# The beginning in turns: shift and scale by pairs of units, and both first tiles over two chunks of u at a time

## The chip, the cores and the metric

One NeuronCore of a Trainium2 chip. The metric is the device time of one execution in microseconds, the median of several runs. The kernel is one launch: four layers of a small diffusion backbone, 256 latent and 256 context tokens of width 1024, all in float32.

## What is computed

Each layer modulates a normalised stream, mixes tokens and runs a gated MLP. Only the first step of layer 0 matters here:

```python
s_lat, s_ctx = silu(c), silu(c_ctx)
m_lat = split(s_lat @ mod_w[0] + mod_b[0], 6)      # shift, scale, gate, shift, scale, gate
m_ctx = split(s_ctx @ mod_w[0] + mod_b[0], 6)
u_lat = rmsnorm(x, g[0]) * (1 + m_lat[1]) + m_lat[0]
u_ctx = rmsnorm(ctx, g[0]) * (1 + m_ctx[1]) + m_ctx[0]
q, k, v = split(concat(u_lat, u_ctx) @ a_w_qkv)     # a_w_qkv is 1024 x 1536
```

The matrix mod_w[0] is 1024 x 6144, 24 MB. Its first 1024 columns are the shift and its second 1024 the scale of the first step, so u needs the first 8 MB of it.

## The kernel before

**Weights.** All matrix weights come as tiles of 1 MB (1024 rows by 256 columns) through three raw buffers: SP issues the load (`raw`), ScalarE rounds the tile to its high part (`hi`, w_hi), VectorE subtracts to the low part (`lo`, w_lo), and TensorE (`tile`) makes three matmuls for each of 8 chunks of the inner dimension and each of 2 column blocks: high weights by high u, high weights by low u, low weights by high u (lines 635 to 637).

**Shift and scale.** For layer 0 the modulation matrix comes in 24 *units* of 256 columns, 1 MB each (`unit` on SP, slots `MG`). TensorE multiplies a unit by silu(c) and silu(c_ctx) (`unit_rows`, line 601, 8 matmuls that the trace shows as 16 passes), ScalarE copies the rows (`unit_row`, line 1142), and TensorE turns them into columns (`unit_cols`, line 613, shown as 4 passes). A unit's rows wait until ScalarE has copied those of the unit before. Units 0 to 3 are the shift and units 4 to 7 the scale; two chunks of 128 channels come with each unit. Units 0 to 3 lie in the memory that u takes later, the others elsewhere.

**u.** `u_turns` (line 689) turns 128 x 128 blocks of x and ctx with a diagonal of inverse norms, so that chunk c of stream v stands with its channels on partitions. Behind shift and scale (`finish_mod`, VectorE, line 1410), ScalarE makes the high part of each chunk (`u_his`, line 1099) and VectorE the low part in two steps, a difference and a sum (`u_los`, lines 1467 and 1475).

**Order.** It is written out by hand. Each engine runs its own list and waits on counters. At the start TensorE turns the latent stream's u, then takes units 0 to 7 as they land; VectorE finishes shift and scale once, when all eight are there; `first_tiles` then runs tile 0 and tile 1 over the latent half (256 columns of tokens each) while u is being made, turns the context stream's u in between, and runs both over the context half. Then tiles 2 to 5 follow over all 512 tokens; units 8 to 23 are multiplied between their steps. SP issues in this order: x and ctx (2 MB), units 0 to 3, raw tile 0, units 4 and 5, raw tile 1, units 6 and 7, the rotary table, units 8 to 10, raw tile 2, and then raw tile 3 when tile 0 is done.

Tile 2 writes the banks of tile 0, so it waits until ScalarE has evacuated that (`evac` in `attention_in`, lines 1212 and 1214). ScalarE's list there is hi(2), evacuate tile 0, hi(3), evacuate tile 1, then a root and the copied rows of unit 8.

Of the kernel before, what the change touches and what calls it, by code (L numbers as in the profile page):

```python
# [15 lines left out]
F32 = mybir.dt.float32  # L16
F32R = mybir.dt.float32r
ALU = mybir.AluOpType
# [3 lines left out]
P = 128  # L22
D = 1024
# [154 lines left out]
def build(nc, a, out):  # L178

    es = ExitStack()  # L180
    with es:
# [92 lines left out]

        MG = [place(f"mod_unit{s}", [P, KT, TW], at=U_AT + 8 * D * s) for s in range(4)]
        MG += region(*((f"mod_unit{s}", [P, KT, TW], 8 * D * (s - 4)) for s in range(4, 8)))
# [34 lines left out]
        uh_ready, u_ready = sem("uh_ready"), sem("u_ready")  # L311
        group_in = [sem(f"group_in{g}") for g in range(len(MG))]
        group_done, group_rows, group_cols = sem("group_done"), sem("group_rows"), sem("group_cols")
# [112 lines left out]
        def mods_final(k):  # L426

            return 1 if k == 0 else k // 2 + 2

# [28 lines left out]
        def u_part(k, v, c):  # L458

            return u_ready, U0[k] + KT * v + c + 1  # L460


        def unit_slot(r):

            return (r, 16) if r < 8 else (8 + (r - 8) % 3, 16 * ((r - 8) // 3 + 1))
# [33 lines left out]
        def _(sp):  # L499
# [22 lines left out]
            def unit(r):  # L522

                if r >= 11:
                    sp.wait_ge(group_done, r - 2)
                s = unit_slot(r)[0]
                sp.dma_start(MG[s][:, :, :], a["mod_w"][0, :, r * TW:(r + 1) * TW].rearrange(
                    "(k p) n -> p k n", p=P)).then_inc(group_in[s], 16)
# [12 lines left out]
            raw(2)  # L541
            for n in range(NT):
# [17 lines left out]
        def _(pe):  # L560
            mm = nc.tensor.matmul

            def reduce_mod(k):

                layer, r = divmod(k, 2 * MB)
                if r % 4 != 3:
                    return
                u = r // 4
                if u == 0:
                    pe.wait_ge(mod_final, layer + 1)  # L570
# [14 lines left out]
            def turn_gates(i):  # L585

                pe.wait_ge(mod_final, i + 2)
                nc.tensor.transpose(modp[0:4 * KT, 2 * P:3 * P], gate[:, :, :, :].rearrange("p v j c -> p (v j c)"),
                                    ident).then_inc(gr_turned, 1)
# [15 lines left out]
            def unit_cols():  # L605
# [5 lines left out]
                for cc in range(2):  # L611
                    c = 2 * r + cc
                    last = mm(modp[:, c:c + NMOD * KT + 1:NMOD * KT], MROW[:, r % 2, cc * P:(cc + 1) * P], pick,
                              start=True, stop=True)
# [381 lines left out]
            for i in range(DEPTH):  # L996
# [12 lines left out]
                else:  # L1009
                    first_tiles(n0, q0, 2 * i, (N, TOK))  # L1010
                    issued = 0 if KIND[i] == 2 else 3 if i == 0 else 4
# [32 lines left out]
        def _(act):  # L1044
# [316 lines left out]
        def _(dve):  # L1361
# [18 lines left out]
            def mod(k):  # L1380
# [5 lines left out]
                for j in range(2):  # L1386
                    for v in range(2):
# [4 lines left out]
                        else:  # L1392
                            dve.wait_ge(mod_step, 4 * (k - MOD0) + 2 * j + v - 1)
                            stt(acc, MR[:, k % 2, j, :], S2[:, s:s + 1], acc, ALU.mult, ALU.add).then_inc(mod_step, 1)  # L1394

            def finish_mod(i, part):

# [14 lines left out]
                for v in range(2):  # L1412
                    g = [col("norm_g", (4 * i + n) * KT, KT) for n in range(4)]
                    m = [modv[:, v, j * KT:(j + 1) * KT] for j in range(NMOD)]
                    if c0 == 0:
                        ins = stt(coef[:, v, 0, :], m[1], 1.0, g[0], ALU.add, ALU.mult)
                    if c1 == W:
# [3 lines left out]
                ins.then_inc(mod_final, 1)  # L1421
                dve.wait_ge(mod_final, i + 2 if i else part + 1)

# [533 lines left out]
```

## Time and profile before

| | us |
|---|---|
| median of 3 runs | 2297.76 (2295.22 to 2300.26) |
| the profiled execution | 2295.72 |
| its span, first to last instruction | 2293.9 |
| TensorE busy | 2174.6 (95%) |
| VectorE / ScalarE busy | 1439.0 (63%) / 884.2 (39%) |
| mean granted TensorE clock over the span | 0.978 |

The span is what the profiler saw of instructions; some 2 us of the execution's time lie around it. A busy TensorE may be running at either of its two clock levels, which the profile shows as the granted clock: 1.00 is 2.4 GHz and 0.50 is 1.2 GHz.

### The profile page before, as it was taken

The numbers are of one execution on the slowest core, as the hardware profiler recorded it, in microseconds if no ns is written. First come the engines' busy times: TensorE is split into PE (matmuls) and PEld (weight loads), VectorE is DVE, ScalarE is ACT, GpSimd is POOL, SyncE is SP. The second block draws the span as 40 slices with busy tenths as digits, with TensorE's granted clock in tenths as the row PEclk, the third lists the DMA queues.
The fourth block names the chain that finished last, engine by engine and source line by source line (L and its number), as shares of the span: only waits on it lengthen the run. The fifth ranks groups of instructions, "written<-read, shape, count | busy, mean of one in ns | idle before, by whom it ended". The sixth has DMA issues, their size and how long they took to land.

```text
span 2293.9 us, 28787 instructions
## 1 busy us (share of the span) xinstructions
PE 2174.6 (95%) x11688; PEld 1769.2 (77%) x11688; DVE 1439.0 (63%) x2212; ACT 884.2 (39%) x1329; POOL 215.9 (9%) x253
## 2 busy tenths in 40 slices
PE   5999999999999988899999999998999999998998
PEld 3877788888787755788888786477888878868996
DVE  2426657877756533657877755866687776655553
ACT  3327443332244411343332243845333223455543
POOL 0000001110010015001110001100111100100110
PEclk7999999999999999999999999999999999999999
DMA  9460324546532210324546522022355563304554
GB/s 308 140 209 19 129 91 158 165 148 211 201 117 92 83 37 0 138 90 158 165 148 210 202 88 79 2 101 74 129 171 165 175 205 111 115 29 147 179 188 139
DMA packets 224745, 304.98 MB, mean 133 GB/s; under 512 B 6738, under 2 KB 153243, under 8 KB 224486
## 3 DMA queue, kind: packets, MB, share of 16 engines
q1 hardware_dynamic: 220541, 290.11, 38.3%
q0 software_dynamic: 3664, 12.87, 1.8%
q8 instruction: 93, 1.52, 0.3%
q14 instruction: 38, 0.31, 0.0%
q10 hardware_dynamic: 409, 0.16, 0.0%
HBM read 302.00 MB, written 1.11 MB: 132 GB/s over the span
## 4 chain that ended last, share of the span: by engine, by line
PE 77%; DVE 11%; ACT 5%; DMA 4%; issue 2%; SPq 1%; POOL 0%; DVEq 0%; ACTq 0%; POOLq 0%
PE lo L635 16%; PE lo L637 16%; PE lo L636 16%; PE lo L701 4%; PE lo L702 4%; PE lo L703 4%; DVE w_lo L1377 2%; ACT w_hi L1053 2%; PE hi L701 2%; PE lo L969 2%; PE hi L703 2%; PE hi L702 2%; DMA w_raw<-in_ffn_w_down 1%; PE hi L982 1%; DVE mod_acc L1394 1%
## 5 line engine op out<-in xcount | busy, mean ns | idle before, releaser
L635 PE MATMUL lo<-u_hi,w_hi 128*128 128x512 f32 (+1 forms) x2072 | 736.1, 355 | 9.0 <-DVE w_lo L1377 3.8
L636 PE MATMUL lo<-u_lo,w_hi 128*128 128x512 f32 (+1 forms) x2072 | 722.7, 349 | 0.0
L637 PE MATMUL lo<-u_hi,w_lo 128*128 128x512 f32 (+1 forms) x2072 | 722.1, 349 | 0.0
L1377 DVE TENSOR_TENSOR w_lo<-w_raw,w_hi 128x2048 fp32r<-128x2048 f32 (+1 forms) x182 | 406.7, 2235 | 359.4 <-ACT w_hi L1053 358.4
L1053 ACT ACTIVATE w_hi<-w_raw 128x2048 fp32r<-128x2048 f32 (+1 forms) x182 | 339.7, 1867 | 472.4 <-DMA w_raw<-in_ffn_w_down 263.8
L635 PEld LDWEIGHTS lo<-u_hi,w_hi 128*128 128x128 f32 x2072 | 394.4, 190 | 73.5 <-issue 19.4
L637 PEld LDWEIGHTS lo<-u_hi,w_lo 128*128 128x128 f32 x2072 | 394.2, 190 | 50.4
L636 PEld LDWEIGHTS lo<-u_lo,w_hi 128*128 128x128 f32 x2072 | 394.6, 190 | 49.6 <-issue 1.2
L1394 DVE SCALAR_TENSOR_TENSOR mod_acc<-mod_raw,silu_c,mod_acc 128x512 f32<-128x512 f32 x504 | 395.0, 848 | 5.9 <-DMA mod_raw<-in_mod_w 5.8
L1897 POOL TENSOR_TENSOR mid_lo<-conv,mid_hi 128x512 fp32r<-128x512 f32 (+1 forms) x88 | 117.8, 1358 | 1073.4 <-ACT mid_hi L1356 1073.4
L701 PE MATMUL lo<-w_hi,mid_hi 128*128 128x512 f32 x374 | 147.0, 393 | 3.0 <-DVE u_raw L1439 2.3
L702 PE MATMUL lo<-w_lo,mid_hi 128*128 128x512 f32 x374 | 145.7, 390 | 0.0
L703 PE MATMUL lo<-w_hi,mid_lo 128*128 128x512 f32 x374 | 145.6, 389 | 0.0
L1345 ACT ACTIVATE conv<-lo,par 128x512 f32<-128x512 f32 (+1 forms) x88 | 58.8, 719 | 149.9 <-PE lo L637 149.9
L1356 ACT ACTIVATE mid_hi<-conv 128x512 fp32r<-128x512 f32 (+1 forms) x88 | 46.6, 576 | 162.7 <-DVE conv L1775 162.7
L1761 DVE SCALAR_TENSOR_TENSOR conv<-lo,par,conv 128x510 f32<-128x510 f32 (+1 forms) x88 | 56.3, 680 | 67.1 <-ACT conv L1345 67.1
L701 PEld LDWEIGHTS lo<-w_hi,mid_hi 128*128 128x128 f32 x374 | 70.2, 188 | 20.6 <-issue 4.7
L703 PEld LDWEIGHTS lo<-w_hi,mid_lo 128*128 128x128 f32 x374 | 70.2, 188 | 14.8
L702 PEld LDWEIGHTS lo<-w_lo,mid_hi 128*128 128x128 f32 x374 | 70.2, 188 | 14.1
L1350 ACT ACTIVATE conv<-conv 128x512 f32<-128x512 f32 (+1 forms) x88 | 50.7, 579 | 71.5 <-DVE conv L1766 70.8
L870 PE MATMUL lo<-ident,probs 128*128 128x128 f32 x352 | 57.6, 288 | 12.9 <-DVE probs L1605 12.2
L1775 DVE TENSOR_TENSOR conv<-conv,lo 128x512 f32<-128x512 f32 (+1 forms) x88 | 50.5, 615 | 30.5 <-PE lo L637 30.4
(296 smaller groups left out, 2689.9 us busy)
## 6 DMA issues: line engine op xcount, KB each, us to landing
w_raw<-in_ffn_w_up SPq DMA_DIRECT2D x88, 1024.0 KB, 5.0
mod_raw<-in_mod_w SPq DMA_DIRECT2D x144, 512.0 KB, 3.9
w_raw<-in_ffn_w_down SPq DMA_DIRECT2D x40, 1024.0 KB, 5.0
mod_unit<-in_mod_w SPq DMA_DIRECT2D x24, 1024.0 KB, 6.8
w_raw<-in_a_w_qkv SPq DMA_DIRECT2D x12, 1024.0 KB, 5.5
w_raw<-in_b_w_in SPq DMA_DIRECT2D x12, 1024.0 KB, 5.0
w_raw<-in_a_w_out SPq DMA_DIRECT2D x8, 1024.0 KB, 5.0
w_raw<-in_ffn_w_down SPq DMA_DIRECT2D x8, 512.0 KB, 3.6
```

Of the source, the lines that this page charges most:

```text
L635: mm(o, h3[:, k, c], x, start=(first and k == 0), stop=False)
L636: mm(o, h3[:, k, c], y, start=False, stop=False)
L637: ins = mm(o, l3[:, k, c], x, start=False, stop=(last and k == nr - 1))
L701: mm(o, X[:, kt + j, s], h3[:, j, :], start=first, stop=False)
L702: mm(o, X[:, kt + j, s], l3[:, j, :], start=False, stop=False)
L703: return mm(o, Y[:, kt + j, s], h3[:, j, :], start=False, stop=last)
L870: last = nc.tensor.transpose(t_bank(i, x)[:, at * P:(at + 1) * P], p[:, src:src + P], ident)
L1053: f(WH[:, n % 3, 0:words], RAW[:, n % 3, 0:words], ACT.Copy).then_inc(hi_ready, 1)
L1345: f(CV[:, m, 0:N], bank[2 * ((q0 + 2 * s) % 2) + m][:, 0:N], ACT.Identity, scale=col("ffn_conv_w", (3 * i + 1) * FM + c), bias=col("ffn_co ...
L1377: tt(WL[:, n % 3, 0:words], RAW[:, n % 3, 0:words], WH[:, n % 3, 0:words].bitcast(F32), ALU.subtract).then_inc(lo_ready, 1)
L1394: stt(acc, MR[:, k % 2, j, :], S2[:, s:s + 1], acc, ALU.mult, ALU.add).then_inc(mod_step, 1)
L1897: tt(ML[:, c, 0:N], CV[:, c % 2, 0:N], MH[:, c, 0:N].bitcast(F32), ALU.subtract).then_inc(ml_ready, 1)
```

## The change

The eight units are loaded in pairs, one of the shift and one of the scale, which belong to the same two chunks: columns 0 and 4, 1 and 5, 2 and 6, 3 and 7 (`UNIT_COLS`). They go to other slots (4 to 10, and slot 4 a second time for the eighth), since u's memory is now written while units still come. Raw tile 0 is loaded ahead of the first unit, raw tile 1 ahead of the third, raw tile 2 ahead of the seventh.

With each pair p, VectorE finishes shift and scale of chunks 2p and 2p+1 (`start_mod`), TensorE turns those two chunks of both streams (`start_turns`, into three banks in rotation), ScalarE and VectorE make their high and low parts (`start_los`), and TensorE runs tile 0 and tile 1 over these two chunks and all 512 tokens (`start_tiles`): 24 matmuls of 512 columns. The matmuls of a chunk wait for both streams' pieces. The old `u_turns`, `u_his`, `u_los` and `first_tiles` are no longer called for this step. Later steps are the same but for counter values. Core of the diff:

```diff
+        UNIT_COLS = [0, 4, 1, 5, 2, 6, 3, 7] + list(range(8, MB))
@@ SP
-                if r >= 11:
-                    sp.wait_ge(group_done, r - 2)
+                if r >= 7:
+                    sp.wait_ge(group_done, 1 if r == 7 else r - 3 if r < 11 else r - 2)
             for r in range(8):
+                if r in (0, 2, 6):
+                    raw((0, 1, 1, 2)[r // 2])
                 unit(r)
-                if r in (3, 5):
-                    raw(r // 2 - 1)
...
-            raw(2)
@@ TensorE
-            u_turns(0, 0, range(KT))
             pe.wait_ge(silu_ready, 1)
-            for r in range(8):
-                unit_rows(r)
-                unit_cols()
+            def start_turns(p):
+                for v in range(2):
+                    if p == 0:
+                        pe.wait_ge(diag_ready, 2 * v + 2)
+                    if 2 * p + v >= 3:
+                        pe.wait_ge(u_ready, 2 * (2 * p + v - 2))
+                    for c in (2 * p, 2 * p + 1):
+                        for e in range(2):
...
+                        last.then_inc(u_turned, 1)
+            def start_tiles():
+                for p in range(4):
+                    for r in (2 * p, 2 * p + 1):
+                        unit_rows(r)
+                        unit_cols()
+                    start_turns(p)
+                    for n in range(2):
+                        if p == 0:
+                            pe.wait_ge(lo_ready, n + 1)
...
+                        for k in (2 * p, 2 * p + 1):
+                            if n == 0:
+                                pe.wait_ge(*u_part(0, 1, k))
+                            for m in range(2):
...
+                                mm(o, h3[:, k, c], UH[:, k, :], start=(k == 0), stop=False)
+                                mm(o, h3[:, k, c], UL[:, k, :], start=False, stop=False)
+                                last = mm(o, l3[:, k, c], UH[:, k, :], start=False, stop=(k == KT - 1))
+                        if p == 3:
+                            last.then_inc(tile_done, 1)
@@ ScalarE
-            for r in range(8):
-                unit_row(r)
-                if r in (3, 5):
-                    hi(r // 2 - 1)
-            u_his(0, 0)
-            u_his(0, 1)
+            hi(0)
+            for p in range(4):
+                unit_row(2 * p)
+                unit_row(2 * p + 1)
+                if p == 0:
+                    hi(1)
+                act.wait_ge(mod_final, p + 1)
+                for v in range(2):
+                    act.wait_ge(u_turned, 4 * p + 2 * v + 2)
+                    for c in (2 * p, 2 * p + 1):
...
@@ VectorE
             lo(0)
-            lo(1)
-            finish_mod(0, 0)
-            u_los(0, 0)
-            u_los(0, 1)
+            for p in range(4):
+                start_mod(p)
+                if p == 0:
+                    lo(1)
+                start_los(p)
```

What stands on TensorE at the start, before (modp with mod_unit are a unit's rows, modp with mod_rows its columns, the others with conv and h are turns of u):

```order
L689 MATMUL stat<-conv,h 128x128 x4
L689 MATMUL hi<-conv,h 128x128 x4
L689 MATMUL lo<-conv,h 128x128 x4
L689 MATMUL hi<-conv,h 128x128 x4
L601 MATMUL modp<-mod_unit_111,silu_c 32x256 x8
L613 MATMUL modp<-ident,mod_rows 128x2 x2
L601 MATMUL modp<-mod_unit_112,silu_c 32x256 x8
L613 MATMUL modp<-ident,mod_rows 128x2 x2
L601 MATMUL modp<-mod_unit_113,silu_c 32x256 x8
L613 MATMUL modp<-ident,mod_rows 128x2 x2
```

And at the same place now:

```order
L608 MATMUL modp<-mod_unit_111,silu_c 32x256 x8
L620 MATMUL modp<-ident,mod_rows 128x2 x2
L608 MATMUL modp<-mod_unit_112,silu_c 32x256 x8
L620 MATMUL modp<-ident,mod_rows 128x2 x2
L798 MATMUL stat<-conv,h 128x128 x4
L798 MATMUL hi<-conv,h 128x128 x4
L818 MATMUL lo<-u_hi,w_hi 128x512
L819 MATMUL lo<-u_lo,w_hi 128x512
L820 MATMUL lo<-u_hi,w_lo 128x512
```

The turns have moved behind the first two units, and the first tile's matmuls, which stood behind all eight units, follow these turns; the third unit's rows (mod_unit_113) come 24 matmuls later.

What stands on ScalarE before, from the first copied rows to the first part of u:

```order
L1142 ACTIVATE mod_rows<-modp 128x256 x4
L1053 ACTIVATE w_hi<-w_raw 128x2048
L1142 ACTIVATE mod_rows<-modp 128x256 x2
L1053 ACTIVATE w_hi<-w_raw 128x2048
L1142 ACTIVATE mod_rows<-modp 128x256 x2
L1099 ACTIVATE u_hi<-stat,modv,coef 128x256 x2
```

And now:

```order
L1096 ACTIVATE w_hi<-w_raw 128x2048
L1185 ACTIVATE mod_rows<-modp 128x256 x2
L1096 ACTIVATE w_hi<-w_raw 128x2048
L1207 ACTIVATE u_hi<-stat,modv,coef 128x256 x2
L1207 ACTIVATE u_hi<-hi,modv,coef 128x256 x2
L1185 ACTIVATE mod_rows<-modp 128x256 x2
L1207 ACTIVATE u_hi<-hi,modv,coef 128x256 x2
L1207 ACTIVATE u_hi<-stat,modv,coef 128x256 x2
L1185 ACTIVATE mod_rows<-modp 128x256 x2
```

Two copies and four pieces of u now alternate; the high part of raw tile 1 stands between the first pair's copies and its pieces of u.

## Rows read from the trace of the kernel before

**Rows 1.** The page: span, and TensorE's busy time, share and instructions

```profile
span 2293.9 us, 28787 instructions
PE 2174.6 (95%) x11688; PEld 1769.2 (77%) x11688; DVE 1439.0 (63%) x2212; ACT 884.2 (39%) x1329; POOL 215.9 (9%) x253
```

**Rows 2.** Windows: length, busy us (instructions) by engine, granted clock, DMA share, GB/s

```profile
20.00:30.00 10.00, 7.64 (x91) 4.77 (x90) 0.00 (x0) 2.54 (x5) 0.00 (x0) 0.99 1.10 348
30.00:40.00 10.00, 5.83 (x40) 3.04 (x40) 2.29 (x1) 2.79 (x4) 0.00 (x0) 0.50 1.10 348
```

**Rows 3.** Timeline, TensorE: start, duration, [idle before, releaser]; units 0, 1, 4, 5

```profile
21.14 1.07 PE L601 MATMUL modp<-mod_unit,silu_c 128*32 128x256 f32 x16
...
23.25 1.07 PE L601 MATMUL modp<-mod_unit,silu_c 128*32 128x256 f32 x16
...
32.77 1.93 PE L601 MATMUL modp<-mod_unit,silu_c 128*32 128x256 f32 x16 [3.12 <-DMA mod_unit<-in_mod_w]
...
36.16 1.93 PE L601 MATMUL modp<-mod_unit,silu_c 128*32 128x256 f32 x16
```

**Rows 4.** Timeline, ScalarE and VectorE: high and low part of raw tile 1

```profile
38.77 1.91 ACT L1053 ACTIVATE w_hi<-w_raw 128x2048 fp32r<-128x2048 f32 x1 [0.23 <-DMA w_raw<-in_a_w_qkv]
...
40.71 2.29 DVE L1377 TENSOR_TENSOR w_lo<-w_raw,w_hi 128x2048 fp32r<-128x2048 f32 x1 [7.59 <-ACT w_hi L1053]
```

**Rows 5.** Timeline: unit 7's columns, the first pieces of u, the first matmul

```profile
47.64 1.01 PE L613 MATMUL modp<-ident,mod_rows 128*128 128x2 f32 x4 [0.50 <-ACT mod_rows L1142]
...
50.40 0.88 DVE L1467 SCALAR_TENSOR_TENSOR u_raw<-stat,coef,u_hi 128x256 f32<-128x256 f32 x2 [1.17 <-ACT u_hi L1099]
...
51.19 0.34 DVE L1475 TENSOR_SCALAR u_lo<-u_raw,modv 128x256 fp32r<-128x256 f32 x1
...
51.68 0.55 PE L635 MATMUL lo<-u_hi,w_hi 128*128 128x256 f32 x1 [3.03 <-DVE u_lo L1475]
...
51.84 0.34 DVE L1475 TENSOR_SCALAR u_lo<-u_raw,modv 128x256 fp32r<-128x256 f32 x1
```

**Rows 6.** Timeline, TensorE: matmuls 2 and 25 of tile 0; tile 2's first and sixth

```profile
52.03 0.42 PE L636 MATMUL lo<-u_lo,w_hi 128*128 128x256 f32 x1
...
56.94 0.36 PE L635 MATMUL lo<-u_hi,w_hi 128*128 128x256 f32 x1
...
80.72 0.40 PE L635 MATMUL lo<-u_hi,w_hi 128*128 128x512 f32 x1
...
81.89 0.40 PE L637 MATMUL lo<-u_hi,w_lo 128*128 128x512 f32 x1
```

**Rows 7.** Timeline, TensorE: eight passes of u's turns, early and late

```profile
15.44 2.05 PE L689 MATMUL stat<-conv,h 128*128 128x128 f32 x8 [6.21 <-DVE conv L1459]
...
59.88 1.05 PE L689 MATMUL stat<-conv,h 128*128 128x128 f32 x8
```

**Rows 8.** Windows, TensorE alone: two later gaps and what follows them

```profile
166.90:170.10 3.20, 0.00 (x0) 0.94 0.60 234
170.20:173.00 2.80, 2.80 (x13) 0.50 0.00 0
173.30:176.00 2.70, 2.44 (x9) 1.00 0.02 6
...
688.70:691.50 2.80, 0.00 (x0) 1.00 0.77 247
692.00:695.30 3.30, 3.30 (x8) 0.50 0.15 49
```

**Rows 9.** Timeline, ScalarE: tile 0's evacuation, first and last; high part of raw 3

```profile
75.17 0.60 ACT L1212 ACTIVATE squares<-lo 128x512 f32<-128x512 f32 x1 [6.52 <-PE lo L637]
...
76.70 0.70 ACT L1214 ACTIVATE qkv<-lo,par 128x512 f32<-128x512 f32 x1
80.06 1.92 ACT L1053 ACTIVATE w_hi<-w_raw 128x2048 fp32r<-128x2048 f32 x1 [2.65 <-DMA w_raw<-in_a_w_qkv]
```

**Rows 10.** Chain of waits in order of time: unit 8's columns in tile 2

```profile
90.21 0.34 PE modp L613 x4
```

More of the change, by code:

```diff
@@ L273, in build @@
                             ("x1v_tok", [P, 2, 2, 512], None), ("idft", [P, 4, SEQ], None))
-        MG = [place(f"mod_unit{s}", [P, KT, TW], at=U_AT + 8 * D * s) for s in range(4)]
+        MG = [None] * 4
         MG += region(*((f"mod_unit{s}", [P, KT, TW], 8 * D * (s - 4)) for s in range(4, 8)))
@@ L311, in build @@
         uh_ready, u_ready = sem("uh_ready"), sem("u_ready")
-        group_in = [sem(f"group_in{g}") for g in range(len(MG))]
+        group_in = [None] * 4 + [sem(f"group_in{g}") for g in range(4, len(MG))]
         group_done, group_rows, group_cols = sem("group_done"), sem("group_rows"), sem("group_cols")
@@ L426, in mods_final, with start_slot @@
         def mods_final(k):
-            return 1 if k == 0 else k // 2 + 2
+            return k // 2 + 5
+        def start_slot(p, v):
+            return bank[(4, 6, 7)[(2 * p + v) % 3]]
         def u_slot(v, c):
@@ L777, in _ @@
             pe.wait_ge(par_ready, 2)
-            u_turns(0, 0, range(KT))
             pe.wait_ge(silu_ready, 1)
-            for r in range(8):
-                unit_rows(r)
-                unit_cols()
+            def start_turns(p):
[6 more added lines that the diff above has]
+                        for e in range(2):
+                            b = 2 * v + e
+                            at = (c % 2) * SEQ + e * P
+                            last = mm(start_slot(p, v)[:, at:at + P], H[:, b, c * P:(c + 1) * P], DIAG[:, b, :],
+                                      start=True, stop=True)
+                        last.then_inc(u_turned, 1)
[8 more added lines that the diff above has]
+                            pe.wait_ge(lo_ready, n + 1)
+                        h3, l3 = [W[:, n, :].rearrange("p (k n) -> p k n", n=TW) for W in (WH, WL)]
+                        for k in (2 * p, 2 * p + 1):
+                            if n == 0:
+                                pe.wait_ge(*u_part(0, 1, k))
+                            for m in range(2):
+                                o, c = bank[2 * n + m], slice(m * P, (m + 1) * P)
+                                mm(o, h3[:, k, c], UH[:, k, :], start=(k == 0), stop=False)
[3 more added lines that the diff above has]
+                            last.then_inc(tile_done, 1)
+            start_tiles()
             def turn_q(i, j):
@@ L1009, in _ @@
                 else:
-                    first_tiles(n0, q0, 2 * i, (N, TOK))
+                    if i > 0:
+                        first_tiles(n0, q0, 2 * i, (N, TOK))
                     issued = 0 if KIND[i] == 2 else 3 if i == 0 else 4
@@ L1153, in _ @@
                 h_root(0, b)
-            for r in range(8):
-                unit_row(r)
-                if r in (3, 5):
-                    hi(r // 2 - 1)
-            u_his(0, 0)
-            u_his(0, 1)
+            hi(0)
[8 more added lines that the diff above has]
+                    for c in (2 * p, 2 * p + 1):
+                        f(UH[:, c, v * SEQ:(v + 1) * SEQ], start_slot(p, v)[:, (c % 2) * SEQ:(c % 2 + 1) * SEQ], ACT.Identity,
+                          scale=coef[:, v, 0, c:c + 1], bias=modv[:, v, c:c + 1]).then_inc(uh_ready, 1)
             def exps(i, x):
@@ L1394, in mod, with start_mod, start_los, difference @@
                             stt(acc, MR[:, k % 2, j, :], S2[:, s:s + 1], acc, ALU.mult, ALU.add).then_inc(mod_step, 1)
+            def start_mod(p):
+                dve.wait_ge(group_cols, 2 * p + 2)
+                c = slice(2 * p, 2 * p + 2)
+                for v in range(2):
+                    dst, src = [x.rearrange("p (j c) -> p j c", c=KT)[:, 0:2, c] for x in
+                                (modv[:, v, :], modp[:, v * NMOD * KT:(v + 1) * NMOD * KT])]
+                    ins = tt(dst, src, col("mod_b", 0, 2 * KT).rearrange("p (j c) -> p j c", c=KT)[:, :, c], ALU.add)
+                link(ins)
+                for v in range(2):
+                    ins = stt(coef[:, v, 0, c], modv[:, v, KT + 2 * p:KT + 2 * p + 2], 1.0, col("norm_g", 2 * p, 2), ALU.add, ALU.mult)
+                ins.then_inc(mod_final, 1)
+                dve.wait_ge(mod_final, p + 1)
+            def start_los(p):
+                def difference(v, c):
+                    dve.wait_ge(uh_ready, 4 * p + 2 * v + 2)
+                    s = slice(v * SEQ, (v + 1) * SEQ)
+                    stt(ULF[:, c, s], start_slot(p, v)[:, (c % 2) * SEQ:(c % 2 + 1) * SEQ], coef[:, v, 0, c:c + 1],
+                        UH[:, c, s].bitcast(F32), ALU.mult, ALU.subtract).then_inc(u_diff, 1)
+                parts = [(v, c) for v in range(2) for c in (2 * p, 2 * p + 1)]
+                difference(*parts[0])
+                for x, (v, c) in enumerate(parts):
+                    if x + 1 < 4:
+                        difference(*parts[x + 1])
+                    dve.wait_ge(u_diff, 4 * p + x + 1)
+                    s = slice(v * SEQ, (v + 1) * SEQ)
+                    ts(UL[:, c, s], ULF[:, c, s], modv[:, v, c:c + 1], None, ALU.add).then_inc(u_ready, 1)
             def finish_mod(i, part):
@@ L1414, in finish_mod @@
                     m = [modv[:, v, j * KT:(j + 1) * KT] for j in range(NMOD)]
[L1415 to L1416 removed]
+                    if i:
+                        stt(coef[:, v, 0, :], m[1], 1.0, g[0], ALU.add, ALU.mult)
                     if c1 == W:
```

17 lines of the change are left out of this document (10 added, 7 removed).

## The prediction

> **What bounds the kernel now.** I read the page first: TensorE is busy for 95% of a span of 2293.9 us [rows 1], so only a stretch in which TensorE idles or runs at the lower clock can give time back. The change touches the first 81 us, up to the first matmul of the third projection tile at 80.72 us [rows 6]; behind that its instructions stand as before, one for one. So the sum is one number: when does that matmul (call the moment X) start in the new order?
>
> The windows show what happens before X. From 20 to 30 us the 16 DMA engines move 348 GB/s and TensorE computes for 7.6 us of 10; from 30 to 40 us the stream is as full, TensorE computes 5.8 us, and the granted clock is 0.50, the lower level of 1.2 GHz [rows 2]. This stretch is bound by the weight stream. It can be dated from the waits: TensorE waits for unit 4 until 32.77 us, ScalarE for the raw tile 1 until 38.77 us [rows 3, 4]. Unit 4 is the 8th megabyte behind the two of x and ctx counted in, raw tile 1 the 10th: 3.0 us each. Only then, with all eight units in, come shift and scale, u, and a dense run of TensorE from 51.68 us [rows 5] to X. The idea that the diff follows is plain: fill the waits of the stream with the 29 us of first-tile work that now follow it.
>
> **The stream in the new order.** One step of 3.0 us per megabyte, counted back from 38.77 for the 10th: raw 0 at 17.8, unit 0 at 20.8, unit 1 at 23.8, raw 1 at 26.8, units 2 to 5 at 29.8 to 38.8, raw 2 at 41.8, units 6 and 7 at 44.8 and 47.8. The last unit is 3.0 us later than before, because raw 2 is moved ahead of it. That 3.0 us would count only if TensorE were waiting for unit 7; below it isn't. Unit 7 waits on SP for unit 0's slot, which is free once unit 0's rows are through, some 20 us ahead. Units 8 to 10 now wait for slots until the third and fourth pair; they are wanted after X, and they stand ahead of raw 3, which itself waits for tile 0, so nobody waits for them.
>
> **The first pair.** In the new order TensorE has nothing to do from 9.2 us until unit 0 lands. Before, it idled for 6.21 us from there, and the first turns of u then took 2.05 us for eight passes against 1.05 when fast [rows 7]; so I take the low speed. A unit (its rows, ScalarE's copy, its columns) then takes 36.16 - 32.77 = 3.4 us, against 23.25 - 21.14 = 2.1 us fast [rows 3]. Units 0 and 1: 20.8 + 2 x 3.4 = 27.6. ScalarE next has hi(1), which waits for raw 1 (26.8) and takes 1.9; VectorE then has lo(1), 2.3 [rows 4], ahead of the first difference: 26.8 + 1.9 + 2.3 = 31.0. Without these the difference would start 50.40 - 48.65 = 1.75 us behind the end of the columns (47.64 + 1.01) [rows 5], at 29.35: so the placing of lo(1) costs 1.65 us, once. From the first difference to the first matmul it is 51.68 - 50.40 = 1.28 us where one finished chunk is enough [rows 5]; the new matmul spans both streams and waits for the third piece, two steps of 51.84 - 51.19 = 0.65 later: 2.6 us. First matmul at 33.6.
>
> A pair is 24 matmuls of 512 columns. Fast, one is (81.89 - 80.72)/5 = 0.234 us; slow, twice the (56.94 - 52.03)/23 = 0.213 us of a 256-column one, 0.43 [rows 6]. After the slow units of the old order the clock stayed low from the first matmul at 51.68 to about 57, where a matmul's duration begins to fall (0.42, then 0.36 us), 5.4 us; with the same here 12.6 matmuls run slow and 11.4 fast: 5.4 + 2.7 = 8.1. Bounds: 5.6 (all fast) and 10.2 (all slow). The first pair ends at 41.7.
>
> **Each further pair.** By 41.7 units 2 to 5 have landed, so nothing waits for the stream any more, and what counts is the order on TensorE. It can start the next pair's rows only when the last pair's matmuls are through, and its own matmuls only when rows, columns, shift and scale, ScalarE's four u_hi and VectorE's pieces are through. That is a serial loop:
> two units, 2 x 2.1 = 4.2;
> columns to first difference 1.75 and difference to first matmul 2.6, together 4.35, of which the eight turns fill 1.05 [rows 7] and 3.3 us are idle;
> 24 matmuls, T.
> The old order pays the 4.35 once (as 3.03, with one chunk) and the new one four times.
>
> For T the clock decides. The trace has gaps like this one: TensorE idles from 166.9 to 170.1 and the clock stands at 0.50 in the next 2.8 us and at 1.00 from 173.3; it idles from 688.7 to 691.5 and the next 3.3 us stand at 0.50 [rows 8]. So 3.3 us of each burst run at half speed: 7.7 matmuls, and 16.3 at 0.234 us, T = 3.3 + 3.8 = 7.1. Bounds are 5.6 (no fall) and 8.7 (low for twice as long: 15.8 slow, 8.2 fast). I take 7.1, from the gaps nearest in length.
>
> The Trainium skill speaks against this cut of the work: TensorE: Matmul & The Clock Gate, section HAM oscillation — how this bites in real kernels, tells of matmul bursts that each end in a wait and each start again at the lower clock, and advises to gather them. By that rule no later burst keeps the T of 5.6, and X does not fall to 84.2; by the rows it is 88.7. The two gaps agree with the rule.
>
> **The sum.** X = 41.7 + 3 x (4.2 + 4.35 + 7.1) = 41.7 + 47.0 = 88.7, against 80.72: 8.0 us later. As a balance: the units cost less (two slow and six fast, 19.4, against four and four, 22), the waits for the stream (3.1 us before unit 4 is one) and the second set of turns inside the tiles go, but four waits of 4.35 stand where one of 3.03 stood, and the clock falls in front of each burst.
>
> Behind X I put nothing. The third tile needs tile 0 evacuated: before, that runs from 75.17 to 76.70 + 0.70 [rows 9], 2.3 us behind tile 0's end; now the cover is tile 1's last 12 matmuls, 12 x 0.234 = 2.8, so 0.5 is left. If that cover failed it would cost some tenths. The raw tile 3 is asked for when tile 0 ends, and hi(3) began 4.9 us after ScalarE saw that (80.06) [rows 9]. Tile 0 now ends 2.8 ahead of X instead of 5.5, so hi(3), the evacuation of tile 1 and the first copied rows of unit 8 come nearly 3 us later against TensorE: hi(3) from X + 2.2, evacuation and root to X + 7. TensorE asks for the copied rows in the third tile's fourth step, by the old trace 90.21 - 80.72 = 9.5 us behind X [rows 6, 10]. So 2 us of cover are left; a raw tile that lands 3 us later would cost 1 us.
>
> **Rivals.** (1) *Slower, about +8 us*: the serial loop as above, 0.66 for the T around 7.1 and its neighbours up to 8.7 (X = 93.5, +12.8).
> (2) *No measurable change*: the clock does not fall in the three later gaps. T = 5.6, X = 84.2, +3.4; with a fast first pair too, +0.9. For it: the clock falls only with the end of a gap or behind it, its mean inside the first gap is still 0.94 [rows 8], so a gap may pass without a fall. Against: after both gaps shown, 3.3 and 2.9 us long, it fell. 0.16.
> (3) *Clearly slower, +18*: the clock stays low through the units too, as it did from 30 us on [rows 2]. A pair is then 2 x 3.4 + 4.35 + 8.1 = 19.2, X = 99.4, 2316. For it: units between waits did not lift the clock then. Against: each pair now has seven dense us, and after the turns of u the units at 21.14 and 23.25 ran fast [rows 3]. 0.14.
> (4) *Faster*: the matmuls do fit in the stream's waits. Then only the last pair follows unit 7: 47.8 + 2.1 + 4.35 + 5.6 = 60, X 21 us earlier, 2277. It decides if TensorE has three pairs done by 44.8. By the loop it has one done at 41.7 and the second at 57.4; even with every burst fast the third ends at 70. 0.04, with any gain behind X that I don't see.
>
> **Numbers.** The profiled execution took 2295.72 us, of which the span is 2293.9; the median of the three runs is 2297.76, 2.0 us above it. The sum gives 2303.7 for the former, and 2305.8 for the median, which I forecast as 2306. The range takes in T = 5.6 at the low end (+3.4, 2301) and T = 8.7 (2310.6) at the high one, with the runs' spread of 2.5 us to either side: 2299.5 to 2313. A measurement can tell about 0.2%, 4.6 us, from no change. Slower by more: cases 1 and 3 and a little of 2, 0.81. Within: 0.15. Faster: 0.04.
>
> **What would show it.** In the new profile: the first 512-column matmul near 33.6 us; gaps of about 3.3 us of TensorE ahead of each later burst, their releaser VectorE's u_lo; no wait for mod_unit after unit 1; the clock at 0.50 at the start of each burst; 24 matmuls in about 7 us; the third tile from 88.7 us. I am wrong if a burst starts before its pair's columns are 4 us old, if the gaps don't lower the clock, or if the third tile stalls on tile 0's or tile 1's evacuation.

## The result, and the profile after

| | before | changed |
|---|---|---|
| median, us | 2297.87 (2295.22 to 2300.26, 4 runs) | 2310.48 (2307.66 to 2313.01, 4 runs) |
| ratio, 95% interval | | 1.0058 [1.0041, 1.0076] |
| profiled execution / span, us | 2295.72 / 2293.9 | 2307.66 / 2305.6 |
| X, the third tile's first matmul, us | 80.72 | 87.36 |

The kernel became 12.6 us slower; 8 were forecast. A second measurement of the same kernel gave +11.3 (below). The page of the changed kernel, first section, answers to [rows 1]:

```profile
span 2305.6 us, 28609 instructions
PE 2174.0 (94%) x11592; PEld 1764.0 (77%) x11592; DVE 1439.8 (62%) x2224; ACT 884.4 (38%) x1329; POOL 216.8 (9%) x253
```

TensorE is busy for as long as before (2174.0 against 2174.6 us), and the span is 11.7 us longer, so in the balance the added time is idle. Busy time holds time at the lower clock too: what the new bursts lose to it is balanced in this sum by steps that now run faster, as the rows of the later units do (1.93 us for a unit before [rows 3], 1.07 now). The waits of TensorE in its first 90 us, changed kernel (engine, reading what, what released it: total us, count, longest):

```profile
PE lo L818 <- DVE u_lo L1474: 11.1, 4, 2.8
PE modp L608 <- DMA mod_unit<-in_mod_w: 10.6, 1, 10.6
...
```

One wait for a unit is left, the very first. The 3.12 us before unit 4 [rows 3] are gone, so the change does what it says. In their place stand four waits for VectorE's u_lo, one ahead of each burst, 11.1 us in all. The timeline of TensorE, changed kernel (start, duration, what, [idle before, releaser]): the first pair's rows and turns, then for each burst its first matmul (L818) and the first rows that follow it (L608), and X (L642).

```profile
19.82 1.94 PE L608 MATMUL modp<-mod_unit,silu_c 128*32 128x256 f32 x16 [10.55 <-DMA mod_unit<-in_mod_w]
...
26.50 2.06 PE L798 MATMUL stat<-conv,h 128*128 128x128 f32 x8
...
28.34 1.91 PE L798 MATMUL hi<-conv,h 128*128 128x128 f32 x8
32.90 0.47 PE L818 MATMUL lo<-u_hi,w_hi 128*128 128x512 f32 x1 [2.64 <-DVE u_lo L1474]
...
40.15 1.07 PE L608 MATMUL modp<-mod_unit,silu_c 128*32 128x256 f32 x16
...
43.83 0.61 PE L620 MATMUL modp<-ident,mod_rows 128*128 128x2 f32 x4 [0.50 <-ACT mod_rows L1185]
44.30 1.14 PE L798 MATMUL hi<-conv,h 128*128 128x128 f32 x8
45.27 1.06 PE L798 MATMUL stat<-conv,h 128*128 128x128 f32 x8
49.16 0.50 PE L818 MATMUL lo<-u_hi,w_hi 128*128 128x512 f32 x1 [2.84 <-DVE u_lo L1474]
...
54.84 1.07 PE L608 MATMUL modp<-mod_unit,silu_c 128*32 128x256 f32 x16
...
63.86 0.50 PE L818 MATMUL lo<-u_hi,w_hi 128*128 128x512 f32 x1 [2.83 <-DVE u_lo L1474]
...
71.12 1.07 PE L608 MATMUL modp<-mod_unit,silu_c 128*32 128x256 f32 x16
...
80.14 0.50 PE L818 MATMUL lo<-u_hi,w_hi 128*128 128x512 f32 x1 [2.83 <-DVE u_lo L1474]
...
87.36 0.39 PE L642 MATMUL lo<-u_hi,w_hi 128*128 128x512 f32 x1
```

This is the serial loop. From one burst's first matmul to the next it takes 16.3, 14.7 and 16.3 us (49.16 - 32.90, and so on); the bursts themselves take 7.2, 5.7, 7.3 and 7.2. Two units take 4.15 (40.15 to 44.30). From the end of the columns (43.83 + 0.61) to the first matmul it is 4.7, of which the eight turns fill 1.9. ScalarE and VectorE, changed kernel, show what stands in these 4.7: the first two high parts, which wait for the turns, and the first difference, which waits for them.

```profile
45.53 1.02 ACT L1207 ACTIVATE u_hi<-hi,modv,coef 128x256 fp32r<-128x256 f32 x2 [1.76 <-PE hi L798]
```

```profile
46.66 0.88 DVE L1464 SCALAR_TENSOR_TENSOR u_raw<-hi,coef,u_hi 128x256 f32<-128x256 f32 x2 [1.70 <-ACT u_hi L1207]
```

The first difference comes 2.2 us behind the columns (46.66 - 44.44), and the first matmul 2.5 behind that.

The windows of TensorE alone, changed kernel, show the three later gaps and what follows them (length, busy us (instructions), granted clock, DMA share, GB/s):

```profile
46.40:49.10 2.70, 0.00 (x0) 1.00 0.04 14
49.20:52.60 3.40, 3.40 (x15) 1.00 0.00 0
61.10:63.80 2.70, 0.00 (x0) 1.00 0.90 295
63.90:67.20 3.30, 3.30 (x9) 0.60 0.02 7
77.30:80.10 2.80, 0.01 (x1) 1.00 0.01 4
80.20:83.50 3.30, 3.30 (x11) 0.71 0.00 0
```

Two of three gaps are followed by a mean clock of 0.60 and 0.71, as the gaps of [rows 8] were by 0.50. In the gaps themselves it reads 1.00. The burst at 49.16 kept 1.00, and it is the one of 5.7 us.

### The profile page after: what moved, and what is told of

It reads as the page before. It is cut to its first block, busy times and chain, and to the rows that moved or that the text cites. A ratio compares the mean times of both kernels' runs of the same rounds, so it can differ in the third digit from the quotient of the medians.

```text
span 2305.6 us, 28609 instructions
## 1 busy us (share of the span) xinstructions
PE 2174.0 (94%) x11592; PEld 1764.0 (77%) x11592; DVE 1439.8 (62%) x2224; ACT 884.4 (38%) x1329; POOL 216.8 (9%) x253
## 4 chain that ended last, share of the span: by engine, by line
PE 78%; DVE 11%; ACT 5%; DMA 3%; issue 2%; POOL 0%; SPq 0%; DVEq 0%; ACTq 0%; POOLq 0%
PE lo L642 16%; PE lo L643 16%; PE lo L644 15%; PE lo L708 4%; PE lo L710 4%; PE lo L709 3%; DVE w_lo L1426 2%; ACT w_hi L1096 2%; PE hi L708 2%; PE lo L1011 2%; PE hi L710 2%; PE hi L709 2%; DMA w_raw<-in_ffn_w_down 1%; PE hi L1024 1%; PE modp L608 1%
## 5 line engine op out<-in xcount | busy, mean ns | idle before, releaser
L642 PE MATMUL lo<-u_hi,w_hi 128*128 128x512 f32 (+1 forms) x2008 | 715.9, 357 | 4.6 <-DVE w_lo L1426 3.8
L643 PE MATMUL lo<-u_lo,w_hi 128*128 128x512 f32 (+1 forms) x2008 | 703.5, 350 | 0.0
L644 PE MATMUL lo<-u_hi,w_lo 128*128 128x512 f32 (+1 forms) x2008 | 703.2, 350 | 0.0
L642 PEld LDWEIGHTS lo<-u_hi,w_hi 128*128 128x128 f32 x2008 | 381.0, 190 | 69.0 <-issue 16.2
L644 PEld LDWEIGHTS lo<-u_hi,w_lo 128*128 128x128 f32 x2008 | 380.8, 190 | 50.0
L643 PEld LDWEIGHTS lo<-u_lo,w_hi 128*128 128x128 f32 x2008 | 381.0, 190 | 49.4 <-issue 1.2
L912 PEld LDWEIGHTS lo<-ident,probs 128*128 128x128 f32 x352 | 40.4, 145 | 37.6 <-DVE probs L1686 26.7
```

The lines of the kernel that those rows point to most:

```text
L642: mm(o, h3[:, k, c], x, start=(first and k == 0), stop=False)
L643: mm(o, h3[:, k, c], y, start=False, stop=False)
L644: ins = mm(o, l3[:, k, c], x, start=False, stop=(last and k == nr - 1))
L912: last = nc.tensor.transpose(t_bank(i, x)[:, at * P:(at + 1) * P], p[:, src:src + P], ident)
```

## The experiments

Two theories were set against each other. The first: the loss is the delay of X, made of TensorE's four waits for u and of the lower clock that follows them. The second: X's delay is mostly covered later, and the loss comes from what stands behind X. All ratios are against the kernel before in runs beside it; its median was 2297.97, 2294.93 and 2297.99 us in the three sets. The second set (`old_again`, `old_third`, `lo_behind`, `ahead2`) ran on another chip than the other two, so across sets ratios are compared.

| run | median, us | ratio, 95% | X, us |
|---|---|---|---|
| again | 2309.25 | 1.0049 [1.0031, 1.0068] | 91.03 |
| ahead | 2292.83 | 0.9981 [0.9967, 0.9994] | 71.32 |
| filled | 2303.03 | 1.0018 [1.0007, 1.0029] | 82.27 |
| late | 2304.32 | 1.0024 [1.0013, 1.0035] | 85.30 |
| old_again | 2295.37 | 1.0004 [0.9995, 1.0012] | 80.32 |
| old_third | 2294.74, one run | | 79.31 |
| lo_behind | 2309.13, one run | | 90.24 |
| ahead2 | 2287.74 | 0.9969 [0.9957, 0.9981] | 71.09 |
| gates_last | 2308.86 | 1.0043 [1.0031, 1.0056] | 89.73 |
| old_pad | 2298.66 | 1.0003 [0.9993, 1.0014] | 79.13 |
| ahead2_gates | 2288.40 | 0.9955 [0.9943, 0.9967] | 68.22 |

**The changed kernel once more, and the one before twice more** (no edit).

> The changed kernel once more, nothing edited. In its first profile the third projection tile starts at 87.36 us, 6.6 us later than before, but the whole is 12 us longer; the other 5 us come in at two places far behind, near 930 us (a 1 MB weight tile lands 3 us later beside a load of gate rows) and near 1300 us. Theory (serial loop, and chance meetings of transfers later on): the third tile again near 87.4 us, within 1 us, while the later losses move to other places or sizes. Rival (the later losses belong to the change): the same 3 us at the same weight tile again, and 5 us in all behind 88 us. Time by either: 2306 to 2312.

> The kernel before once more, nothing edited. All four kernels run so far, the shifted kernel before among them, lose about 3 us at one place near 930 us, where a 1 MB weight tile waits beside the load of gate rows; in the one profile of the kernel before the gate rows started 5 us behind the tile and it lost nothing. Theory (chance meeting, and that profile was a lucky one): this profile shows the 3 us as well, tile landing 8 us behind its issue, and a span of 2296 to 2299. Rival (the old start avoids the meeting): the tile lands in 5 us again.

> The kernel before a third time, for a further profile. Theory (chance): the gate rows start 1 to 3 us behind the issue of the weight tile near 921 us in one at least of this and the last profile. Rival (the old start avoids it): 5 us behind in both.

The kernel before has X at 80.72, 80.32 and 79.31, mean 80.1. The changed one has it at 87.36 and now 91.03, and in two later runs whose edits leave the loop alone at 90.24 and 89.73: mean 89.6, 9.5 us later. For `again`, X was expected within 1 us of 87.4, and that was missed. Why X scatters in the changed kernel is seen in the timeline and windows of TensorE in this second profile: pair 3's turns, and the clock over the turns of pair 1 and of pair 3:

```profile
77.65 1.94 PE L798 MATMUL stat<-conv,h 128*128 128x128 f32 x8
79.38 1.92 PE L798 MATMUL hi<-conv,h 128*128 128x128 f32 x8
```

```profile
43.60:47.30 3.70, 3.70 (x18) 0.54 0.76 244
...
77.60:81.20 3.60, 3.60 (x18) 0.53 0.46 161
```

Here the clock fell a second time in a pair, over the turns, which took 3.65 us instead of 1.9; the loops of these two pairs took 17.6 us instead of 16.3. In the units ahead of these turns TensorE idles only for the 0.5 us ahead of each columns step. These two falls, and the 1.6 us that one burst of the first profile saved, make up the 3.7 us between the two X, less the 0.6 by which the first matmul came earlier here. Of the twelve later bursts of these four profiles, eleven fell to the lower clock, some 0.5 to 1.4 us behind their start (mean clock 0.57 to 0.71 over the 3.3 us behind the gap).

**The next pair's units and turns ahead of this pair's matmuls.** The work is the same; only TensorE's order differs, so that u is made while a burst runs.

```diff
-                for p in range(4):
+                def start_units(p):
+                    if p:
+                        pe.wait_ge(mod_final, p)
                     for r in (2 * p, 2 * p + 1):
                         unit_rows(r)
                         unit_cols()
                     start_turns(p)
+                start_units(0)
+                for p in range(4):
+                    if p < 3:
+                        start_units(p + 1)
                     for n in range(2):
```

> The changed kernel with one edit on TensorE: the next pair's units and turns stand ahead of this pair's matmuls, so that shift, scale and the pieces of u of pair p+1 are made while TensorE runs pair p. Nothing is left out. Theory (the four serial waits of 2.6 to 2.8 us and the slow bursts behind them are the loss): the waits for u go, first matmul some 4 to 6 us later than in the changed kernel, the later bursts in a dense row at 5.7 us, third tile at 71 to 74 us, against 87.4 and 80.7: 2285 to 2295. Rival (the cost is in the cut into pairs itself, smaller VectorE steps, more matmuls' starts, another order of loads): the third tile stays at 84 us or later and the time at 2303 or above.

Measured: 2292.83, 16.4 us less than the changed kernel beside it and 4 to 5 less than the kernel before. X in the timeline of TensorE:

```profile
71.32 0.39 PE L642 MATMUL lo<-u_hi,w_hi 128*128 128x512 f32 x1
```

The waits of TensorE from 10 to 72 us, and its windows:

```profile
PE modp L608 <- DMA mod_unit<-in_mod_w: 9.8, 1, 9.8
```

```profile
29.50:35.50 6.00, 4.99 (x57) 1.00 1.11 350
35.50:40.90 5.40, 5.40 (x27) 1.00 1.09 347
...
56.90:60.60 3.70, 3.70 (x19) 0.54 0.44 155
60.30:71.30 11.00, 11.00 (x50) 1.00 0.13 36
```

The wait for u is gone, the clock is at 1.00 in the bursts shown, and X comes at 71.32, 18 us ahead of the changed kernel's mean. Over the last pair's turns (56.90 to 60.60) the clock fell here too, to 0.54, and they took 3.7 us instead of 1.9, though no burst ahead of them had waited. So the loading in pairs is no harm in itself; the order on TensorE, which let each burst follow its own pair's turns at once, is what cost the time.

**The gap filled with idle work.** Ten matmuls of 128 x 128 into a bank that nobody reads then, behind each pair's turns. The waits stay, TensorE is busy in them.

```diff
                     start_turns(p)
+                    for x in range(10):
+                        mm(start_slot(p, 2)[:, 0:P], H[:, 0, 0:P], DIAG[:, 0, :], start=True, stop=True)
```

> The changed kernel with ten extra matmuls of 128 x 128 on a free bank in each of the four waits of TensorE for u, about 2.5 us of work that nobody reads. The order and the waits stay. Theory (the clock falls behind the gap, and that costs 1.5 us in each burst of 7.2 instead of 5.7 us): three bursts fall to 5.7 us, the third tile starts near 83 us instead of 87.4, and the time is 4 to 5 us below the changed kernel's. Rival (the bursts are slow for another reason, as the units' low activity): bursts stay at 7.2 us, third tile at 87 to 88, time unchanged.

Measured: 6.2 us faster than the changed kernel, with the same order and more work; X 82.27. Its timeline at pair 1, and its windows over the fill and the burst behind it:

```profile
44.28 2.40 PE L810 MATMUL hi<-conv,h 128*128 128x128 f32 x20
47.28 0.50 PE L820 MATMUL lo<-u_hi,w_hi 128*128 128x512 f32 x1 [0.60 <-DVE u_lo L1476]
```

```profile
44.30:47.20 2.90, 2.38 (x22) 1.00 0.70 227
47.30:50.60 3.30, 3.30 (x14) 1.00 0.00 0
```

All bursts now take 5.6 to 5.7 us. This tells the two halves of the loss apart: the lower clock is some 6 us of it, in the time as in X (89.6 - 82.3 = 7), and the waits alone keep the kernel 4 to 5 us slower than before, though X is only 2.2 us late.

**A delay of X alone.** The kernel before, with 25 extra matmuls between the first two tiles and the third.

```diff
                     first_tiles(n0, q0, 2 * i, (N, TOK))
+                    if i == 0:
+                        for x in range(25):
+                            mm(modp[:, P:2 * P], H[:, 0, 0:P], DIAG[:, 0, :], start=True, stop=True)
```

> The kernel before with 25 extra matmuls of 128 x 128 between the first two tiles and the third, that nobody reads: the third tile is shifted by 25 x 0.26 = 6.5 us with no other change. Theory (what stands behind the third tile costs the same wherever it begins): the time rises by 6 to 7 us over the kernel before, 2304 to 2305. Rival (any shift of that size costs 5 us more behind it, or the difference lies there): it rises by 11 to 12, 2309 to 2310.

The timeline of TensorE in this run:

```profile
79.80 5.75 PE L1013 MATMUL modp<-conv,h 128*128 128x128 f32 x50
...
85.30 0.48 PE L635 MATMUL lo<-u_hi,w_hi 128*128 128x512 f32 x1
```

X moved by 5.2 us against the mean of 80.1 (the extra work itself holds it from 79.80 to 85.30, 5.5 us), and the time by 6.35 (2304.32 - 2297.97); the ratio gives 5.5, with an interval of 3.0 to 8.0. So a delay of X is paid in full within the noise: 730 us on, at tile 57 in the table below, it is still 6.1. The second theory falls in its main part. Between the 9.5 us of X and the 11.3 and 12.6 us of the time, 2 to 3 us are left. The times alone don't show that these are real, since 9.5 lies within both intervals (7.1 to 15.6 and 9.4 to 17.5 us); in the profiles more does come in behind X.

**lo(1) behind the first pair's pieces.**

```diff
                 start_mod(p)
+                start_los(p)
                 if p == 0:
                     lo(1)
-                start_los(p)
```

> The changed kernel with VectorE's lo(1) behind the first pair's pieces of u instead of ahead of them. The prediction priced its place at 1.65 us of the first pair. Theory by the new trace (ScalarE's second stream, which waits for the slow turns, ends at 31.3 us, and lo(1) at 30.0 is hidden under it): first matmul 3.1 us behind the first pair's last turns' end, as before within 0.3. Rival (the price of the prediction): first matmul 1.3 to 1.7 us earlier.

The timeline of TensorE's first matmul and, ahead of it, ScalarE's second stream:

```profile
30.50 1.02 ACT L1207 ACTIVATE u_hi<-hi,modv,coef 128x256 fp32r<-128x256 f32 x2 [0.63 <-PE hi L798]
...
33.10 0.77 PE L818 MATMUL lo<-u_hi,w_hi 128*128 128x512 f32 x1 [2.64 <-DVE u_lo L1474]
```

No gain: the first matmul stands 2.64 us behind the turns' end (30.46), as in the changed kernel, where it is 32.90 - 30.25 = 2.65. What comes last there is the context stream's turns at half speed, for which ScalarE's second stream waits. The placing of lo(1) costs nothing.

**Behind X: where the rest goes.** To follow the loss through the program I took, in each profile, the start of VectorE's low-part step for weight tile n and its distance from the mean of the three profiles of the kernel before:

| tile (that mean, us) | 5 (124) | 57 (814) | 60 (948) | 97 (1374) | 181 (2276) |
|---|---|---|---|---|---|
| before, old_again, old_third | -0.8 to 0.6 | -1.9 to 1.1 | -1.7 to 1.1 | -1.7 to 1.1 | -0.9 to 0.9 |
| changed | 7.4 | 8.1 | 11.4 | 15.1 | 12.6 |
| again | 11.2 | 11.7 | 15.0 | 17.2 | 15.2 |
| late | 5.3 | 6.1 | 9.4 | 9.7 | 10.8 |
| ahead | -8.5 | -6.5 | -3.1 | 0.8 | -0.3 |
| ahead2 | -9.1 | -7.7 | -4.2 | -3.6 | -7.8 |

Between tiles 57 and 60 each of these edited kernels loses 3.3 to 3.5 us, and the unedited one nothing. Further steps stand between tiles 60 and 97 (3.7 us in the changed kernel and 3.9 in `ahead`, 0.3 in `late`), and in the changed kernel 2 to 2.5 us are gone again by the last tile; no run takes these by themselves. The place of the first step is layer 1's output projection. SP asks there for a raw tile, and POOL, which has stored the gate rows to a scratch buffer, asks for them back. For each kernel stand here, first, the timeline of SP, POOL and ScalarE there, and below it the row on the tile from the view of DMA issues (count, size, us from issue to landing). The kernel before:

```profile
921.71 0.37 SPq L512 DMA_DIRECT2D w_raw<-in_b_w_out  x1
922.44 1.08 POOL L1796 DMA_DIRECT2D gate_hyena<-gates_scratch  x2 [4.41 <-DMA gates_scratch<-gate_rows]
926.74 1.92 ACT L1053 ACTIVATE w_hi<-w_raw 128x2048 fp32r<-128x2048 f32 x1 [10.29 <-DMA w_raw<-in_b_w_out]
```

```profile
w_raw<-in_b_w_out SPq DMA_DIRECT2D x1, 1024.0 KB, 5.0
```

The changed kernel:

```profile
928.46 1.08 POOL L1877 DMA_DIRECT2D gate_hyena<-gates_scratch  x2 [3.20 <-DMA gates_scratch<-gate_rows]
928.92 0.37 SPq L519 DMA_DIRECT2D w_raw<-in_b_w_out  x1
936.99 1.92 ACT L1096 ACTIVATE w_hi<-w_raw 128x2048 fp32r<-128x2048 f32 x1 [13.34 <-DMA w_raw<-in_b_w_out]
```

```profile
w_raw<-in_b_w_out SPq DMA_DIRECT2D x1, 1024.0 KB, 8.1
```

Before, the tile is issued 0.73 us ahead of the gates and lands in 5.0 us; now the gates are issued 0.46 us ahead and the tile takes 8.1. What turned the order is the store to scratch, which POOL waits for 4.41 us before and 3.20 now. For `old_again` and `old_third` a late tile was expected in one at least, as a matter of chance. That was missed: in both the tile is issued ahead of the gates, by 1.0 and 1.2 us, and lands in 4.9. In `again` it is issued 0.35 us behind them and lands in 8.3, so in the profiles the step goes with the program and is no chance of one run. Two runs took this place by itself: the changed kernel with the gates' load held until the tile has landed, and the kernel before with 25 matmuls in TensorE's idle time ahead of unit 0, which lengthen its program and delay nothing at X.

```diff
+                if k == 2:
+                    n = FIRST["out", 1] + 3
+                    pool.wait_ge(raw_in[n % 3], 16 * (n // 3 + 1))
                 for v in range(OV[k]):
```

> The changed kernel with one wait added on POOL: the two loads of gate rows in layer 1 are issued only when the 1 MB weight tile beside them (the last of the output projection) has landed. In three profiles of the kernel before, SP issued that tile about 0.5 us ahead of the gate rows and it landed in 5 us; in the changed kernel and in every other edit the gate rows are issued ahead of it, and it lands in 8 us and more. Theory (the order of these two issues is worth the 3.3 us that every edited kernel loses there): the tile lands in 5 us, the high part behind it starts 3 us earlier against what stands around, and the time falls by about 3 us against the changed kernel, to 2306 or 2307. Rival (the tile is late for another reason, or another wait takes over at once): no gain, 2309 to 2310.

```diff
             pe.wait_ge(par_ready, 2)
+            for x in range(25):
+                mm(bank[0][:, 0:P], ident, ident, start=True, stop=True)
             u_turns(0, 0, range(KT))
```

> The kernel before with 25 extra matmuls of 128 x 128 on a free bank at TensorE's start, in its idle time from 10 to 16 us, that nobody reads. The program is as long as that of the shifted kernel, while the third tile starts where it did, at 80 to 81 us. Theory (what the edited kernels lose behind the third tile comes from the program's length, as the fetches of instructions move to other places): the gate rows are issued ahead of the weight tile near 921 us, the tile lands in 8 us, and the time rises by 3 to 5 us. Rival (it comes from the shift in time): tile in 5 us, time unchanged within 1 us.

The same two views of the first of them (gates_last), SP and POOL alone:

```profile
930.91 0.37 SPq L519 DMA_DIRECT2D w_raw<-in_b_w_out  x1
936.47 1.08 POOL L1880 DMA_DIRECT2D gate_hyena<-gates_scratch  x2 [9.26 <-DMA w_raw<-in_b_w_out]
```

```profile
w_raw<-in_b_w_out SPq DMA_DIRECT2D x1, 1024.0 KB, 5.0
```

And of the second (old_pad):

```profile
921.70 1.08 POOL L1798 DMA_DIRECT2D gate_hyena<-gates_scratch  x2 [3.31 <-DMA gates_scratch<-gate_rows]
922.05 0.37 SPq L512 DMA_DIRECT2D w_raw<-in_b_w_out  x1
```

```profile
w_raw<-in_b_w_out SPq DMA_DIRECT2D x1, 1024.0 KB, 8.4
```

In the profiles both do what they were made for: held back, the gates let the tile land in 5.0 us, and the distance at tile 60 is that of tile 57 (10.4 and 10.3); in the padded kernel, whose X (79.13) is not late, the order turns, the tile takes 8.4 and the distance grows from 1.2 to 4.9. In the times neither shows: 2308.86 is not to be told from again's 2309.25, and 2298.66 is a ratio of 1.0003, at most 3.2 us by its interval, where 3 to 5 us more were expected. The three profiled executions of the kernel before (2293.91 to 2295.72) lie below the medians of that kernel beside them (2294.93 and 2297.87), while that of old_pad is at its median, so a distance between profiles overstates what the medians differ by. So the meeting of the two transfers and its 3.3 us are shown for the profiled executions, and that it makes up the missing 2 to 3 us is not: whether the timed runs of the kernel before always have the good order, or the step is made good later in them, stays open.

**Further along the same line.** On top of `ahead`, each raw tile is loaded behind its pair of units instead of ahead of it, and its high and low parts come one pair later:

```diff
             for r in range(8):
-                if r in (0, 2, 6):
-                    raw((0, 1, 1, 2)[r // 2])
                 unit(r)
+                if r in (1, 3, 7):
+                    raw((0, 1, 1, 2)[r // 2])
@@ ScalarE
-            hi(0)
...
-                if p == 0:
-                    hi(1)
+                if p < 2:
+                    hi(p)
...
```

> The kernel with the next pair's units ahead of this pair's matmuls, and the raw tiles each loaded behind a pair of units instead of ahead of it, with high and low parts made one pair later. Theory (with the serial waits gone, the first unit's landing sets the start, 3.0 us earlier by one megabyte): first unit at 16.2 instead of 19.2 us, third tile at 66 to 69 us against 71.3, time 2285 to 2291. Rival (TensorE then waits for raw tile 1 by as much): third tile at 71, no gain.

And the same with the wait of `gates_last`:

> The fastest edit so far, the next pair's units ahead of this pair's matmuls with raw tiles behind each pair of units, and the wait on POOL that holds the gate rows of layer 1 back until the weight tile has landed. Theory: 3 us below that kernel, 2284 to 2286. Rival (the wait gains nothing): 2287 to 2289.

`ahead2` gave 2287.74, 7.2 us less than the kernel before beside it; `ahead2_gates` 2288.40, 9.6 less. Both beat both kernels. X was expected at 66 to 69 us in `ahead2` and stands at 71.09, level with `ahead`, and at 68.22 in the second. The first unit did come 2.4 us earlier (16.75 against 19.20), and TensorE waits for no raw tile, but in the profile of `ahead2` the clock fell over the turns of two pairs; over the first of them it shows

```profile
32.00:35.60 3.60, 3.60 (x18) 0.54 1.09 352
```

In `ahead2_gates` the turns of the later pairs ran at full speed, 2.0 us each. The ratios of the two overlap in part (0.9957 to 0.9981 against 0.9943 to 0.9967), so the wait's own worth is not resolved here either.

## Why the prediction was right, and where it failed

**The direction and the place.** Slower by 0.41% to 0.76%; the forecast was slower by about 0.36%, as the first rival's serial loop, and the time lies inside the range. That the loop on TensorE takes the place of the waits for the stream is shown by `ahead`, that the clock is about half of the loss (6.2 of 11.3 us) by `filled`, and that X's delay is not covered later by `late`.

**The stream and the first pair.** "Unit 0 at 20.8" came at 19.82, and the first matmul at 32.90 instead of 33.6, but not by the steps given. "So the placing of lo(1) costs 1.65 us, once" is wrong (`lo_behind`). What fills the time from the end of the columns (26.63) to the first matmul is the turns, 26.50 to 30.25: 3.75 us at half speed, and 2.65 behind them. (The granted clock reads 1.00 over them, so this speed is read from the durations, 3.75 against 1.9 in later pairs.) That the sum came near was luck: one error stood in for another. Burst 0 took 7.2 us where 8.1 was taken: by the prediction's own durations that is 8 slow matmuls (8 x 0.43 + 16 x 0.234), not 12.6; it was like the later bursts, not like the old order's first tile.

**Each further pair.** "Columns to first difference 1.75 and difference to first matmul 2.6, together 4.35, of which the eight turns fill 1.05 and 3.3 us are idle": the term that was mis-sized. The 1.05 of [rows 7] is eight passes, and eight turns are sixteen: 1.9 us, shown above as two rows of 8. So the idle part is 2.8 us, not 3.3. The whole is 4.7, not 4.35, for another reason: the 1.75 was read where u's latent turns were long done, as ScalarE in the kernel before shows, whose first high part was released by VectorE's coef:

```profile
49.26 1.02 ACT L1099 ACTIVATE u_hi<-stat,modv,coef 128x256 fp32r<-128x256 f32 x2 [1.68 <-DVE coef L1416]
```

Now it waits for turns that stand behind the columns, so the first difference comes at 2.2; from there to the first matmul it is 2.5, near the 2.6 taken. Where the clock falls over the turns too, as in two pairs of the second profile, it is 6.05 (43.81 to 49.86), and the loop 17.6 us instead of the forecast 15.65. That second fall was the condition of rival 3, in part: the units stayed fast (4.15 us for two, 4.2 taken), the turns did not always.

**The clock.** T = 7.1 was taken and 7.2 to 7.3 measured, at 0.60 and 0.71 in the 3.3 us behind the gap; rival 2's condition held for one burst. (The upper bound of 8.7 is 8.6 by the prediction's own figures: 6.6 us at 0.43 are 15.3 slow matmuls.) The Trainium skill, TensorE: Matmul & The Clock Gate, section HAM oscillation — how this bites in real kernels, says that bursts which each end in a wait each start again at the lower clock, and to gather them. The traces agree in eleven of twelve later bursts, in gaps of 2.5 to 2.8 us, with the difference that the clock fell some 0.5 to 1.4 us into the burst and not ahead of it; `ahead`, whose bursts follow other work of TensorE without a wait, shows 1.00 over its bursts in the windows above.

**X and what stands behind it.** X was put at 88.7 and came at 87.36 and 91.03, so 6.6 and 10.3 us against its own old row and 9.5 in the mean of four profiles against the mean of three. That the loops added up to 47.2 us in the first profile where 47.0 was taken was partly luck too: one burst without a fall made up for the two longer loops. "Behind X I put nothing" is the step that failed most: in the two profiles of the changed kernel the last tile is 12.6 and 15.2 us late, 5.4 and 4.3 more than X, and in the medians 2 to 3 us are left, which the noise may hold. The causes weighed there, evacuation and raw tile 3, are not where the distance grows; in the profiles it grows by 3.3 us at layer 1's output projection, 840 us later, by a change in the order of two transfers, and again between tiles 60 and 97, where the cause is open.

## What to carry over

Before work is cut into smaller bursts to fill the waits of a stream, write the loop that one burst closes over all engines, and count its wait once for every burst: 3.03 us once [rows 5] became 2.8 four times, with the clock's fall on top. Where the pieces are independent, put the next burst's preparation ahead of this burst's matmuls; the same loads and the same work were then 16 us faster. And count a step in the unit in which its row counts it: a row of eight passes was four turns here, not eight.

## What was not expected of the hardware

Two issues half a microsecond apart on different queues decide how long a 1 MB tile takes: issued 0.73 us ahead of the gates' load it landed in 5.0 us, issued 0.46 or 0.35 us behind it in 8.1 and 8.4. Their order hung on a small store, 840 us behind the edit, that POOL waited for 4.4 to 4.9 us in the three profiles of the kernel before and 3.2 to 3.6 in the edited ones; why it became quicker is not shown. And units in which TensorE idled only for 0.5 us ahead of each columns step were followed, in two of three later pairs of one profile, by turns at a mean clock of 0.53 to 0.54, in the same code whose turns ran at full speed in the other pair and in the first profile. What brings this fall is not shown.
